# Two mixers interleaved head by head, and small weights fetched from scratch: a change to a hybrid encoder block

## The chip, the cores and the metric

The kernel runs on the 8 cores of one Trainium2 chip. Each core computes 2 of the 16 sequences, with the same program and without talking to the others. The time is device microseconds of the slowest core. Engines are named as in the profile: PE is TensorE's matmul, PEld its weight load, DVE is VectorE, ACT is ScalarE, POOL is GpSimd, and SP is SyncE, which here only issues DMAs.

## What is computed

One block of an encoder over x (16, 2048, 1024): two token mixers on one normalised input, merged through sigmoid gates, one output projection, then a gated feed-forward layer with a causal convolution of width 3, and a last norm. The reference, cut:

```python
u = rmsnorm(x, g_mix[l])
z = u @ w_in[l]
za, zq, zf, zi, zg, zga, zgb = jnp.split(z, splits, axis=-1)
ya = s5_mixer(za, ...)      # 32 groups of 64 complex states: x_t = L x_{t-1} + B u_t ; y_t = Re(C x_t) + D u_t
ya = jax.nn.gelu(ya)
ya = ya * jax.nn.sigmoid(ya @ w_glu[l] + b_glu[l])
yb = hgrn2_mixer(zq, zf, zi, zg, lb_all[l], hg_norm_gain[l])   # 4 heads, S_t = diag(f_t) S_{t-1} + (1-f_t) i_t^T
m = jax.nn.sigmoid(zga) * (ya @ w_pa[l]) + jax.nn.sigmoid(zgb) * (yb @ w_pb[l])
x = x + m @ w_out[l]
x = x + conv_ffn(rmsnorm(x, g_ffn[l]), w_up[l], w_conv[l], b_conv[l], w_down[l])
```

## The kernel before

A core works through 8 blocks of 512 tokens (2 sequences of 4). A preamble of about 250 us makes the small S5 matrices (Bm, Cm, T1, T2) on VectorE, while POOL's DMAs convert the large weights to bf16 into a scratch in HBM, `wscratch`, as 28 groups of [128, 8, 512]. Groups 0 to 4 are w_in's columns for za, zq, zf, zi and zg, 5 and 6 those of the gate zga, 7 and 8 those of zgb, 9 and 10 w_out, 11 to 21 w_up, 22 to 27 w_down. `wfetch(gid)` brings a group of 1 MB into the next of three buffers wbuf0 to wbuf2 in turn; it is a DMA of the SP queue, which takes its DMAs strictly in the order of the program and stops at the first that must wait. A fetch waits until TensorE has read the group that was in its buffer, three fetches back. w_glu, w_pa and w_pb are not among the groups: they are loaded once and stay in SBUF (24 KB per partition).

A block has these stages.
- Projections: five groups, each 4 outputs of 8 matmuls of 512 columns.
- The mixer, over i = 0 to 3, that is over 4 heads of HGRN2 and 4 quarters of S5. `h_A` prepares a head (Ln, a scan, two Exp, products, four transposes, four score matmuls, mask); `h_B` runs 8 chunks of 64 tokens, each a round from VectorE (state Sf) over ScalarE (copy to Sb) to TensorE; `h_C` normalises the head, with a matmul against ones. `s5_A` has 64 matmuls of 64 columns on 32 rows of the array (operand Bm) and 8 scans on VectorE into Vs; `s5_B` has 24 VectorE operations, of which the last but one is the cast to LSb; `s5_C` has 128 matmuls of 64 columns on 32 columns of the array (operand Cm), which read Vs and LSb, then one addition on VectorE and GELU on ScalarE.
- GLU: 16 matmuls with w_glu. Merge: 8 outputs (two halves of 4), each 8 matmuls with zga's weights, 4 with w_pa, 8 with zgb's, 4 with w_pb. Then w_out, with `norm_tile` of each of the 4 token tiles behind it, and `norm_to_uT` (32 transposes and 8 copies).
- Up projection: 11 groups g, 22 m, each m two outputs; ScalarE makes two copies of each and one Silu, VectorE four convolution steps and a product. Then the norm of the next block's x, already fetched to `xn`, and then the down projection.

Order: `Interleave` runs several Python functions as chains that are switched after each recorded operation, so each engine's queue has their operations in turn. Every engine then runs its queue in order, waiting on semaphores. The loop around the mixer is

```python
for i in range(4):
    Interleave([lambda i=i: s5_A(i), lambda i=i: h_A(i)]).run()
    Interleave([lambda i=i: s5_B(i), lambda i=i: h_B(i)]).run()
    Interleave([lambda i=i: s5_C(i), lambda i=i: h_C(i)]).run()
```

There are 8 PSUM banks, handed out in turn by `nbank`, which passes over banks that are held.

Of the kernel before, what the change touches and what calls it, by code (L numbers as in the profile page):

```python
# [19 lines left out]
DM = 1024  # L20
# [212 lines left out]
def build_program(nblk=NBLK, nseq=2, dbg=False):  # L233
# [18 lines left out]
    NG = 28  # L252
# [5 lines left out]
    with ctx:  # L258
# [41 lines left out]
        ARENA_KB = 96  # L300
# [10 lines left out]
        Vs = B_(88, [128, 4, 2, NT], BF16)  # L311
# [219 lines left out]

        def wfetch(gid, kts=8):
# [61 lines left out]
        for idx, (s, bi) in enumerate(blocks):  # L594
            if True:
# [40 lines left out]
                def h_A(h):  # L636
                    lbc = lbv[:, h:h + 1]
# [31 lines left out]
                def h_B(h):  # L669
                    bo = nbank(hold=True)  # L670
# [12 lines left out]
                    kv(1)  # L683
                    for c in range(8):
# [10 lines left out]
                        if c + 2 < 8:  # L695
                            kv(c + 2)
# [24 lines left out]
                def s5_A(i):  # L721
                    jz = i
                    for pl in range(2):
                        bks = [nbank(hold=True) for _ in range(4)]
                        for b in range(8):
                            for jl in range(4):
                                q = jl
                                T(C("matmul", pb[bks[jl]][:, b::8], lhsT=Bm[32 * q:32 * q + 32, jz, b, pl, :],
                                    rhs=zaT.a[32 * q:32 * q + 32, jz, b::8], start=(b == 0), stop=(b == 7), tile_position=(32 * q, 0)),
                                  r=["Bm"] + zaT.k(jz), w=[pbk(bks[jl])], sig=(b == 7))  # L730
                        for jl in range(4):
                            V(C("tensor_tensor_scan", out=Vs.a[:, jl, pl], data0=mask8, data1=pb[bks[jl]][:], initial=0.0, op0=ALU.mult, op1=ALU.add),
                              r=[pbk(bks[jl]), "cst"], w=Vs.k(jl))
                            held.discard(bks[jl])
# [43 lines left out]
                def s5_C(i):  # L778
                    jz = i
# [40 lines left out]
                wga = [None, None]  # L820
                for half in range(2):
                    wga = wfetch(5 + half)
                    wgb = wfetch(7 + half)
                    for m in range(4):
                        ct = half * 4 + m
                        b1 = nbank()
                        mm_fm(b1, wga, m, uT)
                        A(C("activation", out=siga.a, in_=pb[b1][:], func=AF.Sigmoid), r=[pbk(b1)], w=siga.k())
                        b2 = nbank()
                        for kt in range(4):  # L830
                            T(C("matmul", pb[b2][:], lhsT=wpa[:, kt, ct * 128:(ct + 1) * 128], rhs=yaT.a[:, kt], start=(kt == 0), stop=(kt == 3)),
                              r=["wpa"] + yaT.k(kt), w=[pbk(b2)], sig=(kt == 3))
                        V(C("tensor_tensor", out=t1.a, in0=pb[b2][:], in1=siga.a, op=ALU.mult), r=[pbk(b2)] + siga.k(), w=t1.k())
                        b3_ = nbank()
                        mm_fm(b3_, wgb, m, uT)
                        A(C("activation", out=sigb.a, in_=pb[b3_][:], func=AF.Sigmoid), r=[pbk(b3_)], w=sigb.k())
# [156 lines left out]
```

How the kernel before makes its waits and increments, by code:

```python
                def body(engine, e=e):  # L120
                    seen = {}
                    for ins in self.q[e]:
                        for ev in ins["deps"]:
                            if ev[0] == "e" and ev[1] == e and e == "tensor":
                                continue
                            sem, val = resolve(ev)
                            k = id(sem)
                            if seen.get(k, 0) >= val:
                                continue
                            seen[k] = val
                            engine.wait_ge(sem, val)
                        if ins["kind"] == "op":
                            r = ins["fn"](engine)
                            if ins["sig"]:
                                r.then_inc(self.sem[e], 1)
                        elif ins["kind"] == "dma":
                            engine.dma_start(out=ins["out"], in_=ins["in_"]).then_inc(ins["sem"], 16)
```

## Time and profile before

| | |
|---|---|
| median of 3 runs | 3710.93 us (3640.19 to 3811.06) |
| the profiled execution | 3641.86 us, span 3640.3 us on its slowest core |
| PE busy | 2181.0 us (60%) |
| DVE busy | 2008.4 us (55%) |
| ACT busy | 1368.7 us (38%) |
| chain that ended last | PE 48%, DVE 25%, issue 12%, ACT 12%, DMA 2% |

The spans of the 8 cores are 3625.8 to 3640.3 us, with a mean granted TensorE clock of 0.787 to 0.790. Busy shares are averages over stages with different limits, so they say little by themselves; the chain's shares say which engine the end of the program hangs on, and "issue" in it is time for which the profile shows nothing that was waited for. Nearly every instruction is recorded by one helper (line 202), so groups are told apart by their operands: sb_Bm is s5_A, sb_Cm is s5_C, sb_Sf and sb_Sb are the state of h_B, wbuf is a fetched group.

### The profile page before, as it was taken

How to read it: one execution, taken by the hardware profiler on the slowest of the kernel's cores; microseconds unless marked ns; L12 is line 12 of the kernel's file. 1: busy time of each engine (PE TensorE's matmuls, PEld its weight loads, DVE VectorE, ACT ScalarE, POOL GpSimd, SP SyncE). 2: the span in 40 equal slices, each digit the busy share in tenths (PEclk: the TensorE clock that was granted, in tenths of full speed). 3: DMA queues.
4: the chain of work that ended last, by engine and by line, in shares of the span. 5: the costliest groups of instructions: out<-in, count | busy, mean ns of one | idle time of the engine just before them, and what ended most of it. 6: DMA issues, size and time to landing. Idle time of an engine off the chain costs nothing.

```text
span 3640.3 us, 49045 instructions; the slowest of 8 cores (3625.8 to 3640.3 us)
## 1 busy us (share of the span) xinstructions
PE 2181.0 (60%) x15264; PEld 1069.4 (29%) x15264; DVE 2008.4 (55%) x3215; ACT 1368.7 (38%) x2295; POOL 256.8 (7%) x815
## 2 busy tenths in 40 slices
PE   0005379733977359753788349773697438783497
PEld 0002134321433134321334124331343214341243
DVE  6864648255463646446482655646473563826556
ACT  1023227322472226422373225622274224722254
POOL 1020002000010001000020000100010000200011
PEclk9997589855988579875899559885798659995699
DMA  9987024300323004220233003230043102340033
GB/s 139 103 134 124 1 70 148 125 24 1 118 107 141 1 24 153 108 82 1 93 125 139 9 1 129 103 134 1 24 162 107 74 1 93 125 148 1 1 128 122
DMA packets 84511, 302.21 MB, mean 83 GB/s; under 512 B 5664, under 2 KB 45728, under 8 KB 57632
## 3 DMA queue, kind: packets, MB, share of 16 engines
q1 hardware_dynamic: 37872, 250.80, 19.4%
q0 software_dynamic: 46384, 48.27, 8.8%
q8 instruction: 128, 2.10, 0.2%
q14 instruction: 127, 1.04, 0.1%
HBM read 313.76 MB, written 45.61 MB: 99 GB/s over the span
## 4 chain that ended last, share of the span: by engine, by line
PE 48%; DVE 25%; issue 12%; ACT 12%; DMA 2%; DVEq 1%; ACTq 0%; SPq 0%; POOL 0%; POOLq 0%
PE ps_pb L202 48%; DVE sb_arena L202 23%; ACT sb_arena L202 7%; ACT L202 3%; DVE sb_Sf L202 1%; DMA sb_wbuf<-wscratch 1%; DVEq L131 1%; ACT sb_Sb L202 1%; DVE sb_LS L202 1%; ACT sb_stat L202 0%; DMA sb_arena<-s5b 0%; DVE sb_Bm L202 0%; DVE sb_Cm L202 0%; ACTq L131 0%; DMA sb_arena<-x 0%
## 5 line engine op out<-in xcount | busy, mean ns | idle before, releaser
L202 PE MATMUL ps_pb<-sb_arena,sb_wbuf 128*128 128x512 bf16 x4864 | 1082.9, 381 | 0.4 <-DMA sb_wbuf<-wscratch 0.4
L202 PEld LDWEIGHTS ps_pb<-sb_arena,sb_wbuf 128*128 128x128 bf16 x4864 | 478.0, 98 | 577.3 <-issue 12.0
L202 ACT ACTIVATE sb_arena<-ps_pb 128x512 bf16<-128x512 f32 (+2 forms) x704 | 412.8, 593 | 471.8 <-PE ps_pb L202 462.4
L202 DVE SCALAR_TENSOR_TENSOR sb_arena<-sb_arena,sb_pv 128x512 f32<-128x512 bf16 x704 | 513.7, 749 | 70.3 <-ACT sb_arena L202 33.0
L202 PE MATMUL ps_pb<-sb_identb,sb_arena 128*128 128x128 bf16 x640 | 94.4, 287 | 749.7 <-ACT sb_arena L202 468.5
L202 ACT ACTIVATE sb_arena<-sb_arena 128x512 bf16<-128x512 f32 (+4 forms) x417 | 300.5, 729 | 599.1 <-PE ps_pb L202 294.8
L202 DVE TENSOR_TENSOR sb_arena<-sb_arena 128x512 bf16<-128x512 bf16 (+6 forms) x717 | 423.4, 591 | 147.9 <-ACT sb_arena L202 83.4
L202 PE MATMUL ps_pb<-sb_wbuf,sb_arena 128*128 128x512 bf16 x2176 | 483.3, 383 | 10.3 <-DMA sb_wbuf<-wscratch 7.4
L202 DVE TENSOR_TENSOR sb_arena<-ps_pb,sb_arena 128x512 f32<-128x512 f32 (+1 forms) x256 | 177.1, 692 | 515.7 <-PE ps_pb L202 510.3
L202 PE MATMUL ps_pb<-sb_arena,sb_Sb 128*128 128x64 bf16 x224 | 47.4, 212 | 513.2 <-ACT sb_Sb L202 513.2
L202 ACT ACTIVATE sb_Sb<-sb_Sf 128x128 bf16<-128x128 f32 x224 | 69.7, 311 | 754.7 <-DVE sb_Sf L202 601.6
L202 ACT ACTIVATE sb_arena<-ps_pb,sb_pv 128x512 f32<-128x512 f32 (+1 forms) x448 | 337.9, 757 | 31.8 <-PE ps_pb L202 15.9
L202 ACT ACT_TABLE_LOAD x132 | 169.4, 1283 | 362.9 <-DVE sb_arena L202 185.9
L202 PEld LDWEIGHTS ps_pb<-sb_wbuf,sb_arena 128*128 128x128 bf16 x2176 | 214.0, 99 | 274.0 <-issue 25.9
L202 PEld LDWEIGHTS ps_pb<-sb_identb,sb_arena 128*128 128x128 bf16 x640 | 62.7, 127 | 780.4 <-issue 767.0
L202 DVE TENSOR_TENSOR_SCAN sb_arena<-sb_cst,ps_pb 128x512 bf16<-128x512 f32 x256 | 287.6, 1196 | 0.0
L202 POOL COPY sb_hprev<-sb_arena 128x2 bf16<-128x2 bf16 x352 | 118.6, 337 | 1378.3 <-ACT sb_arena L202 1378.3
L202 PE MATMUL ps_pb<-sb_arena,sb_Bm 32*128 32x64 bf16 x2048 | 146.3, 288 | 71.9 <-DVE sb_arena L202 71.9
L202 PEld LDWEIGHTS ps_pb<-sb_arena,sb_Sb 128*128 128x128 bf16 x224 | 23.3, 104 | 546.9 <-issue 546.9
L202 POOL COPY sb_arena<-sb_hprev 128x2 bf16<-128x2 bf16 x352 | 70.9, 201 | 1273.2 <-DVE sb_arena L202 1272.1
L202 PE MATMUL ps_pb<-sb_arena 64*128 64x128 bf16 (+1 forms) x512 | 130.8, 284 | 38.6 <-DVE sb_arena L202 38.2
L202 DVE TENSOR_TENSOR sb_arena<-sb_T,sb_arena 128x256 f32<-128x256 bf16 x256 | 132.2, 516 | 24.8 <-DVE sb_arena L202 2.4
(65 smaller groups left out, 1379.8 us busy)
## 6 DMA issues: line engine op xcount, KB each, us to landing
sb_wbuf<-wscratch SPq DMA_DIRECT2D x208, 1024.0 KB, 5.0
sb_arena<-x SPq DMA_DIRECT2D x32, 512.0 KB, 8.2
out<-sb_arena POOLq DMA_DIRECT2D x32, 512.0 KB, 8.4
sb_wbuf<-wscratch SPq DMA_DIRECT2D x16, 768.0 KB, 4.2
wscratch<-w_up POOLq DMA_DIRECT2D x22, 512.0 KB, 7.6
wscratch<-w_in POOLq DMA_DIRECT2D x9, 1024.0 KB, 70.4
wscratch<-w_down POOLq DMA_DIRECT2D x4, 1024.0 KB, 56.3
wscratch<-w_out POOLq DMA_DIRECT2D x2, 1024.0 KB, 78.3
```

Source lines behind the costliest of these rows:

```text
L131: engine.wait_ge(sem, val)
L202: return lambda e: getattr(e, name)(*a, **k)
```

## The change

1. The mixer's loop is pipelined over heads: s5_A(0) and h_A(0) run ahead, then each iteration interleaves four chains: s5_B(i) with s5_C(i) behind it, h_B(i) with h_C(i) behind it, s5_A(i+1), and h_A(i+1). What A leaves for B and C (Vs, ebt, Kh, sT) is held twice, in an arena that is 12 KB larger. s5_A takes two banks at a time instead of four, h_B makes its kv product one chunk ahead instead of two.
2. w_glu, w_pa and w_pb become groups 28, 29 and 30 of the scratch and are fetched in every block; their conversion stands last among POOL's. The merge is two passes over the 8 outputs, first sigmoid(zga) with w_pa into mT, then sigmoid(zgb) with w_pb added to it.
3. The next block's four `norm_tile` move from behind the up projection to its g = 7.

```diff
-        Vs = B_(88, [128, 4, 2, NT], BF16)
+        Vsb = [B_(88, [128, 4, 2, NT], BF16), B_(96, [128, 4, 2, NT], BF16)]
...
+        P.dma("gpsimd", ws_d[28][:, 0:4, :], w_glu_d.rearrange("(kt p) c -> p kt c", p=128), writes=[("ws", 28)])
...
-                    kv(1)
...
-                        if c + 2 < 8:
-                            kv(c + 2)
+                        if c + 1 < 8:
+                            kv(c + 1)
...
-                        bks = [nbank(hold=True) for _ in range(4)]
-                        for b in range(8):
-                            for jl in range(4):
+                        for j0 in (0, 2):
+                            bks = {jl: nbank(hold=True) for jl in (j0, j0 + 1)}
+                            for b in range(8):
+                                for jl in (j0, j0 + 1):
...
+                Interleave([lambda: s5_A(0), lambda: h_A(0)]).run()
                 for i in range(4):
-                    Interleave([lambda i=i: s5_A(i), lambda i=i: h_A(i)]).run()
-                    Interleave([lambda i=i: s5_B(i), lambda i=i: h_B(i)]).run()
-                    Interleave([lambda i=i: s5_C(i), lambda i=i: h_C(i)]).run()
+                    chains = [lambda i=i: (s5_B(i), s5_C(i)), lambda i=i: (h_B(i), h_C(i))]
+                    if i < 3:
+                        chains += [lambda i=i: s5_A(i + 1), lambda i=i: h_A(i + 1)]
+                    Interleave(chains).run()
+                wgl = wfetch(28, kts=4)
...
-                for half in range(2):
-                    wga = wfetch(5 + half)
-                    wgb = wfetch(7 + half)
-                    for m in range(4):
+                for pas, (gw, gg, ysrc, sbuf_) in enumerate(((29, 5, yaT, siga), (30, 7, ybT, sigb))):
+                    wp_ = wfetch(gw)
+                    for half in range(2):
+                        wg_ = wfetch(gg + half)
+                        for m in range(4):
...
                     wu = wfetch(11 + g)
+                    if more and g == 7:
+                        for tt_ in range(4):
+                            norm_tile(tt_, xn)
...
                 if more:
-                    norm_to_uT(GM, xn)
+                    norm_to_uT(GM, xn, tiles_done=True)
```

How the order moves is seen at two places. The first is TensorE's queue in the mixer, from the end of a head on. Before, s5_C (Cm) and the s5_A (Bm) behind it stand in long runs:

```order
L202 MATMUL ps_pb<-sb_arena,sb_Sb 128x64 x2
L202 MATMUL ps_pb<-sb_arena 128x128
L202 MATMUL ps_pb<-sb_arena,sb_Cm 32x64 x2
L202 MATMUL ps_pb<-sb_arena,sb_onesb 128x512
L202 MATMUL ps_pb<-sb_arena,sb_Cm 32x64 x126
L202 MATMUL ps_pb<-sb_arena,sb_Bm 128x64 x9
```

In the changed kernel the same queue has, from the first s5_C matmul of an iteration on:

```order
L202 MATMUL ps_pb<-sb_arena,sb_Cm 32x64
L202 MATMUL ps_pb<-sb_arena 128x128
L202 MATMUL ps_pb<-sb_arena,sb_Bm 128x64
L202 MATMUL ps_pb<-sb_arena,sb_Cm 32x64
L202 MATMUL ps_pb<-sb_arena 128x128
L202 MATMUL ps_pb<-sb_arena,sb_Bm 128x64
L202 MATMUL ps_pb<-sb_arena,sb_Cm 32x64
L202 MATMUL ps_pb<-sb_arena,sb_Bm 128x64
```

The s5_C of head i and the s5_A of head i+1 now take turns, one matmul each, for 48 and 43 of them, and only the last 80 or so of s5_C stand in a row.

The second is the SP queue over the mixer and the merge (the x rows fetch the next block's input). Before, these are groups 5, 7, 6, 8, 9 and 10 in turn:

```order
L137 DMA sb_wbuf2<-wscratch 128x4096
L137 DMA sb_wbuf0<-wscratch 128x4096
L137 DMA sb_wbuf1<-wscratch 128x4096
L137 DMA sb_wbuf2<-wscratch 128x4096
L137 DMA sb_wbuf0<-wscratch 128x4096
L137 DMA sb_wbuf1<-wscratch 128x4096
L137 DMA sb_arena<-x 128x1024 x4
```

In the changed kernel, groups 28, 29, 5, 6, 30, 7, 8, 9 and 10:

```order
L137 DMA sb_wbuf2<-wscratch 128x2048
L137 DMA sb_wbuf0<-wscratch 128x4096
L137 DMA sb_wbuf1<-wscratch 128x4096
L137 DMA sb_wbuf2<-wscratch 128x4096
L137 DMA sb_wbuf0<-wscratch 128x4096
L137 DMA sb_wbuf1<-wscratch 128x4096
L137 DMA sb_wbuf2<-wscratch 128x4096
L137 DMA sb_wbuf0<-wscratch 128x4096
L137 DMA sb_wbuf1<-wscratch 128x4096
L137 DMA sb_arena<-x 128x1024 x4
```

Group 30 goes into wbuf0 where 29 was, and 9 into wbuf0 where 30 was; the groups behind them in the queue go into the other two buffers.

## Rows read from the trace of the kernel before

**Rows 1.** Stretches of block 3: mixer, then merge with output projection
```profile
core 3: us, PE busy (x) PEld busy (x) DVE busy (x) ACT busy (x) POOL busy (x), PEclk, DMA share, GB/s
1154.50:1326.10 171.60, 55.23 (x888) 33.12 (x887) 108.38 (x196) 38.57 (x71) 0.71 (x1) 0.54 0.02 7
1326.10:1400.00 73.90, 64.23 (x308) 29.93 (x309) 25.78 (x40) 29.96 (x48) 0.00 (x0) 0.98 0.32 114
```

**Rows 2.** Timeline of DVE, heads 0 and 1: start, us, operation, [idle before it]
```profile
1157.83 1.22 DVE L202 TENSOR_TENSOR_SCAN sb_arena<-sb_cst,sb_arena 128x512 f32<-128x512 f32 x1
...
1166.22 8.99 DVE L202 TENSOR_TENSOR_SCAN sb_arena<-sb_cst,ps_pb 128x512 bf16<-128x512 f32 x8
1175.38 1.32 DVE L202 TENSOR_TENSOR sb_arena<-sb_T,sb_arena 128x256 f32<-128x256 bf16 x2 [0.17 <-DVE sb_arena L202]
...
1187.45 0.43 DVE L202 CAST sb_arena<-sb_LS 128x512 bf16<-128x512 f32 x1
...
1195.69 0.75 DVE L202 SCALAR_TENSOR_TENSOR sb_arena<-sb_arena,sb_pv,ps_pb 128x512 f32<-128x512 bf16 x1
...
1244.02 0.41 DVE L202 TENSOR_SCALAR sb_arena<-sb_arena,sb_lbv 128x512 bf16<-128x512 bf16 x1 [4.29 <-ACT sb_arena L202]
```

**Rows 3.** Timeline of PE, head 0: a change of shape, and runs of one shape
```profile
1162.39 0.28 PE L202 MATMUL ps_pb<-sb_arena,sb_Bm 32*128 32x64 bf16 x1
1162.61 0.29 PE L202 MATMUL ps_pb<-sb_identb,sb_arena 128*128 128x128 bf16 x1
...
1168.69 1.08 PE L202 MATMUL ps_pb<-sb_arena,sb_Bm 32*128 32x64 bf16 x29 [0.84 <-DVE sb_arena L202]
...
1192.37 3.21 PE L202 MATMUL ps_pb<-sb_arena,sb_Cm 128*32 128x64 bf16 x126
```

**Rows 4.** Timeline of PE in the moments where s5_C ends, heads 0 and 1
```profile
1195.34 0.24 PE L202 MATMUL ps_pb<-sb_arena,sb_Cm 128*32 128x64 bf16 x2
1195.52 0.28 PE L202 MATMUL ps_pb<-sb_arena,sb_Bm 32*128 32x64 bf16 x4
...
1238.56 0.30 PE L202 MATMUL ps_pb<-sb_arena,sb_Cm 128*32 128x64 bf16 x2
1238.80 0.39 PE L202 MATMUL ps_pb<-sb_arena,sb_Bm 32*128 32x64 bf16 x5
```

**Rows 5.** Timeline of DVE, ACT and PE at the end of the up projection
```profile
1055.27 0.69 DVE L202 TENSOR_TENSOR sb_arena<-sb_arena 128x512 bf16<-128x512 bf16 x1
1066.90 0.69 DVE L202 TENSOR_TENSOR sb_arena<-sb_arena 128x512 bf16<-128x512 bf16 x1 [0.17 <-DVE sb_arena L202]
...
1065.30 1.58 ACT L202 ACTIVATE sb_arena<-sb_arena 128x512 bf16<-128x512 f32 x2 [0.80 <-DVE sb_arena L202]
...
1070.23 0.27 PE L202 MATMUL ps_pb<-sb_identb,sb_arena 128*128 128x128 bf16 x1 [15.99 <-ACT sb_arena L202]
...
1078.86 3.20 PE L202 MATMUL ps_pb<-sb_identb,sb_arena 128*128 128x128 bf16 x29 [2.61 <-ACT sb_arena L202]
1081.89 38.15 PE L202 MATMUL ps_pb<-sb_wbuf,sb_arena 128*128 128x512 bf16 x176
```

**Rows 6.** Stretch at the end of head 0, columns as in rows 1
```profile
1195.30:1195.60 0.30, 0.30 (x18) 0.16 (x12) 0.30 (x1) 0.00 (x0) 0.00 (x0) 1.00 0.00 0
```

**Rows 7.** The page's DMA issues: count, KB each, median us to landing
```profile
sb_wbuf<-wscratch SPq DMA_DIRECT2D x208, 1024.0 KB, 5.0
```

**Rows 8.** Timeline of PE: waits for a fetched group, and a start after rest
```profile
936.89 1.89 PE L202 MATMUL ps_pb<-sb_arena,sb_wbuf 128*128 128x512 bf16 x8 [0.21 <-DMA sb_wbuf<-wscratch]
...
958.41 12.25 PE L202 MATMUL ps_pb<-sb_wbuf,sb_arena 128*128 128x512 bf16 x56 [1.04 <-DMA sb_wbuf<-wscratch]
...
976.76 13.59 PE L202 MATMUL ps_pb<-sb_arena,sb_wbuf 128*128 128x512 bf16 x56
```

**Rows 9.** DMA issues between 930 and 950 us, columns as in rows 7
```profile
sb_wbuf<-wscratch SPq DMA_DIRECT2D x2, 1024.0 KB, 6.5
```

**Rows 10.** A stretch with three fetches and x under way, columns as in rows 1
```profile
956.00:962.00 6.00, 4.66 (x22) 1.88 (x20) 2.13 (x4) 0.74 (x1) 0.00 (x0) 1.00 0.99 300
```

More of the change, by code:

```diff
@@ L352, in nbank @@
                     break
+                tries += 1
+                if tries % NPB == 0:
+                    assert Interleave.current is not None and tries < 100000, "PSUM banks exhausted"
+                    Interleave.current.switch()
             if hold:
@@ L721, in s5_A @@
                 def s5_A(i):
+                    Vs = Vsb[i % 2]
                     jz = i
                     for pl in range(2):
[L724 to L734 removed]
+                        for j0 in (0, 2):
+                            bks = {jl: nbank(hold=True) for jl in (j0, j0 + 1)}
+                            for b in range(8):
+                                for jl in (j0, j0 + 1):
+                                    q = jl
+                                    T(C("matmul", pb[bks[jl]][:, b::8], lhsT=Bm[32 * q:32 * q + 32, jz, b, pl, :],
+                                        rhs=zaT.a[32 * q:32 * q + 32, jz, b::8], start=(b == 0), stop=(b == 7), tile_position=(32 * q, 0)),
+                                      r=["Bm"] + zaT.k(jz), w=[pbk(bks[jl])], sig=(b == 7))
+                            for jl in (j0, j0 + 1):
+                                V(C("tensor_tensor_scan", out=Vs.a[:, jl, pl], data0=mask8, data1=pb[bks[jl]][:], initial=0.0, op0=ALU.mult, op1=ALU.add),
+                                  r=[pbk(bks[jl]), "cst"], w=Vs.k(jl))
+                                held.discard(bks[jl])
                 def s5_B(i):
+                    Vs = Vsb[i % 2]
                     js = slice(4 * i, 4 * i + 4)
@@ L819, in build_program @@
                         dbg_out(zaT.a[:, i_], zaT.k(i_))
-                wga = [None, None]
-                for half in range(2):
-                    wga = wfetch(5 + half)
-                    wgb = wfetch(7 + half)
-                    for m in range(4):
[L825 to L836, printed above, removed]
-                        b4 = nbank()
-                        for kt in range(4):
-                            T(C("matmul", pb[b4][:], lhsT=wpb[:, kt, ct * 128:(ct + 1) * 128], rhs=ybT.a[:, kt], start=(kt == 0), stop=(kt == 3)),
-                              r=["wpb"] + ybT.k(kt), w=[pbk(b4)], sig=(kt == 3))
-                        V(C("tensor_tensor", out=sigb.a, in0=pb[b4][:], in1=sigb.a, op=ALU.mult), r=[pbk(b4)] + sigb.k(), w=sigb.k())
-                        V(C("tensor_tensor", out=mT.a[:, ct], in0=t1.a, in1=sigb.a, op=ALU.add), r=t1.k() + sigb.k(), w=mT.k(ct))
@@ new lines, in build_program @@
+                for pas, (gw, gg, ysrc, sbuf_) in enumerate(((29, 5, yaT, siga), (30, 7, ybT, sigb))):
[3 more added lines that the diff above has]
+                        for m in range(4):
+                            ct = half * 4 + m
+                            b1 = nbank()
+                            mm_fm(b1, wg_, m, uT)
+                            A(C("activation", out=sbuf_.a, in_=pb[b1][:], func=AF.Sigmoid), r=[pbk(b1)], w=sbuf_.k())
+                            b2 = nbank()
+                            for kt in range(4):
+                                T(C("matmul", pb[b2][:], lhsT=wbuf[wp_][:, 2 * kt + half, m * 128:(m + 1) * 128], rhs=ysrc.a[:, kt], start=(kt == 0), stop=(kt == 3)),
+                                  r=[("wb", wp_)] + ysrc.k(kt), w=[pbk(b2)], sig=(kt == 3))
+                            if pas == 0:
+                                V(C("tensor_tensor", out=mT.a[:, ct], in0=pb[b2][:], in1=sbuf_.a, op=ALU.mult), r=[pbk(b2)] + sbuf_.k(), w=mT.k(ct))
+                            else:
+                                V(C("tensor_tensor", out=t1.a, in0=pb[b2][:], in1=sbuf_.a, op=ALU.mult), r=[pbk(b2)] + sbuf_.k(), w=t1.k())
+                                V(C("tensor_tensor", out=mT.a[:, ct], in0=t1.a, in1=mT.a[:, ct], op=ALU.add), r=t1.k() + mT.k(ct), w=mT.k(ct))
```

28 lines of the change are left out of this document (15 added, 13 removed).

## The prediction

> **What bounds the kernel now.** I first cut block 3 of 8 into its stages. In the merge TensorE is the bound: 64.23 of 73.90 us busy at granted clock 0.98; in the mixer before it (171.6 us) nobody is full: TensorE 55, VectorE 108, ScalarE 39 us busy, clock 0.54 [rows 1]. In the up projection VectorE sets the pace: from one of the 22 m to the next it takes 3.88 us (1055.27 to 1066.90 is three of them), while TensorE has been through with its matmuls since 1054.24 and stands still for 15.99 us [rows 5]. So the mixer has to be read as a chain, head by head. In head 0 VectorE begins h_A's scan at 1157.83 and the 8 scans of s5_A at 1166.22, reaches at 1187.45 the cast that releases the s5_C matmuls, and starts the addition of s5_C at 1195.69 (over at 1196.44) [rows 2]. Between heads it idles 4.29 us (before 1244.02) [rows 2], because GELU with a table load before and behind it stands on ScalarE ahead of the next head's Ln. B and C of head 0 are 1175.2 to 1196.4, 21.2 us. With four such and 20.8 for A of head 0 (1154.5 to 1175.2), a full head is (171.6 - 20.8 - 21.2) / 3 = 43.2 us. VectorE works 27 us of it, so 16 us a head is the most that pipelining can win.
>
> **Part 1, heads pipelined.** Three Interleave runs per head become one of four chains, in which A of head i+1 goes along with B and C of head i. No work is removed. What decides is the order that results on each engine; I walked the middle iteration with the durations of the rows. Zero is the end of the addition of the head before.
> - VectorE up to the cast: the s5_B work with five state updates between takes 12.7 us now (1175.2 to 1187.9) [rows 2]. Added are six h_A operations, one scan of 1.22 [rows 2] and five of at most 0.69 (that is what one of this size takes [rows 5]), starting a little into one another: 4.1; and two s5_A scans at 8.99 / 8 = 1.12: 2.2 [rows 2]. Ln is still behind GELU and two loads: of the 4.3 us two operations of 0.66 cover 1.3, and 2.9 stay. About 1.0 is waited for TensorE, whose queue stands in front of the transposes until h_A has made their input at 12 us. Sum 22.9 us until the cast.
> - TensorE behind the cast: its queue holds 98 more matmuls (43 of s5_A, 48 of s5_C, 7 of h_B and h_C), nearly each of another array shape than the one before, then 80 of s5_C alone. In a row of their own, 29 of s5_A go in 1.08 us and 126 of s5_C in 3.21 [rows 3]. But across a change of shape the next starts 0.22 us after the one before (1162.39, 1162.61) [rows 3]; from s5_C to s5_A it is 0.23 to 0.24 (1238.56 to 1238.80) at half clock and 0.17 to 0.18 (1195.34 to 1195.52) [rows 4] at clock 1.00 [rows 6]. That is 95 changes x 0.215 = 20.4, the 80 alone 2.0, the ones-matmul 0.4: 22.8 us at half clock. At full clock 95 x 0.163 + 1.5 = 17.0; for s5_A to s5_C, which is in no row at either clock, I take the 0.22 of s5_A to the 128x128 kind, and 0.06 less at full clock, as in the other direction. Since the s5_C burst of 3 us already brought the clock up at its end [rows 3, 6], this longer stretch should have it for its later half: 19.2 (17.0 to 22.8).
> - The addition of s5_C and its latency: 0.9.
> One pipelined iteration is 22.9 + 19.2 + 0.9 = 43.0 us (40.8 to 46.6), against 43.2 now. The s5_A and s5_C matmuls, which took 2 and 3 us, now take as long as what was to be hidden.
>
> The Trainium skill (TensorEngine Tiling, Key Properties) says that changing the tiling mode, not just the tile, drains the engine; this speaks against the change, since it would hold between s5_A and s5_C too. No run so far shows that pair. If it holds, the sum is the one here; if it doesn't, it is that of rival 1.
>
> The whole mixer: A of head 0 is 20.8 now; scans can start after two banks instead of four and go ahead of the mask, about 1.3 less: 19.5. The first pipelined iteration is 2.9 shorter (its Ln waits for no GELU). The last (B and C of head 3) stays 21.2: its ones-matmul still stands ahead of most of s5_C. 19.5 + 3 x 43.0 - 2.9 + 21.2 = 166.8 against 171.6: **-4.8 us** per block.
>
> **Part 2, small weights through the rotating buffers.** Three fetches more per block go over SP into three buffers, and the merge runs in two passes. Its matmuls, activations and VectorE operations stay as many. What moves is when a buffer comes free. w_pa (group 29) is held through all of pass 0; w_pb (30) takes its buffer, so it can only be issued when the pass is over, and groups 7 and 8 stand behind it on SP. TensorE's next matmul needs 7. Likewise group 9 takes w_pb's buffer and is issued when pass 1 is over, with 10 behind it; the output projection needs both within 2 us. Now only the last two fetches are a little late: waits of 0.21 and 1.04 us, 1.3 in all [rows 8].
> The price: one fetch takes 5.0 us to land [rows 7], two issued 2.6 us apart have a median of 6.5 [rows 9], and 1 MB more at the 300 GB/s of a busy stretch [rows 10] is 3.5. So of two issued together the first lands after some 5.4 (5.0 to 6.0) and the second after 8.0 (7.0 to 8.5). After such a rest TensorE starts at half clock: 56 matmuls took 13.59 us [rows 8], and at the 0.216 each of 176 in 38.15 [rows 5] they would take 12.1, so 1.5 more. Pass boundary 8.0 + 1.5, output projection 5.4 + 1.5, less the 1.3 of now: **+15.1 us** per block (12.7 to 16.5). Nothing covers it: TensorE is the bound there and takes its queue in order.
>
> **Part 3, norm of the next block inside the up projection** (at g = 7, in 7 blocks). Removed: ScalarE's norm behind the last m, from 1065.84 until the transposes at 1078.86, during which TensorE and VectorE idle [rows 5]. Added: the same 12.8 us between m = 13 and 14. VectorE has some 1.7 us of work left when ScalarE turns to the norm, and starves; ScalarE needs 1.3 for the next m's first input; so VectorE's end moves from 1067.6 by about 12.7 to 1080.3. VectorE is the pace here and cannot make it up. TensorE is 13 us ahead and loses nothing. The transposes are then already done, and the down projection starts at 1079.3 instead of 1081.89: 2.5 less. But the run of 29 transposes [rows 5] that brought the clock up is spread now, and the first matmuls cost 1.5 to 3 more. The norm is not hidden, since it stops the engine that feeds the pace-maker: **0 us** (-1.5 to +2).
>
> **Preamble.** Reads of 5 MB go from the front of POOL's queue to behind w_down's conversion; the first one is needed after the first mixer. 0 (-5 to +5 in all).
>
> **Sum**, against the profiled execution's own 3641.9 us: 8 x (-4.8 + 15.1) = +82, rounded down for the preamble's lighter start, so **3720 us**. The three runs shown spread from 3640 to 3811 with a median of 3711; the profiled one agrees with the lowest, and it is that kind that I forecast.
>
> **Rivals.**
> 1. Between s5_A and s5_C a change of shape costs nothing. Then VectorE bounds the iteration: 22.9, three updates 1.0, six scans 6.7, h_C 1.4, the addition 0.8, latency 0.7: 33.5. Mixer 138.3, -33.3; 8 x (-33.3 + 15.1) = -146: 3496 us, **faster**. It is over 2% faster only if an iteration stays below 36.5. For it: VectorE has 16 us idle per head. Against: each change of shape in the rows shows the gap [rows 3, 4]. 0.15.
> 2. TensorE has full clock nearly throughout and the changes go at 0.14: 39.5 us an iteration, mixer 156.3, which eats up the merge's price: 3640 us, **same**. For it: from 12 us on it hardly rests. Against: the mixer's mean clock of 0.54 [rows 1], in spite of stretches of such alternation. 0.20.
> 3. The norm's stop starves TensorE too, as its refill goes at half clock: +3 on 7 blocks, 3741 us. 0.05.
>
> **From this to the numbers.** About 2% (73 us) is what a measurement of this kernel can tell. The forecast case has 0.60: iterations of 41 to 46.6 and a merge of 12.7 to 16.5 give 3655 to 3815; of it 0.38 lie above 3715 and 0.22 below. With the rivals: faster 0.15, same 0.42, slower 0.43. The range 3610 to 3815 leaves out rival 1 and a little above.
>
> **What would show it.** After the change: two new waits of TensorE for wbuf in each block, about 8 and 5 us, some 105 us in all; in the mixer long alternations of s5_A and s5_C matmuls 0.15 to 0.24 us apart, iterations near 43 us, and TensorE's busy time there up by over half; the up projection 12 us longer, and no gap of 16 us behind it. The prediction is wrong if iterations are under 38 us, if the merge's waits for DMA are below 8 us a block, or if the up projection with its tail is over 4 us shorter.

## The result, and the profile after

The changed kernel takes 3815.4 us (median of 10 executions; the profiled one 3813.9, span 3812.1) and is **slower**: ratio to the kernel before 1.047, interval [1.046, 1.049]. I had forecast 3720 us, a loss of 78 us, and put the upper end of my range at 3815; the loss is 172 us. Some executions of most kernels here, this one too, take a few per cent longer with one half of the chip at a lower clock; ratios are over the others, and where few of these were left I give the profiled execution.

The same stages of block 3, mixer, merge with output projection, up projection, and the stretch until the down projection (columns as in rows 1):

```profile
core 4: us, PE busy (x) PEld busy (x) DVE busy (x) ACT busy (x) POOL busy (x), PEclk, DMA share, GB/s
1214.70:1389.00 174.30, 105.76 (x881) 54.78 (x884) 104.28 (x194) 38.35 (x71) 0.45 (x1) 0.51 0.02 7
1389.00:1476.80 87.80, 67.65 (x303) 30.33 (x304) 27.02 (x42) 29.10 (x47) 0.00 (x0) 0.91 0.35 132
1476.80:1565.00 88.20, 78.76 (x348) 35.18 (x353) 63.92 (x92) 70.07 (x117) 16.54 (x74) 0.93 0.34 120
1565.00:1580.30 15.30, 4.05 (x33) 2.40 (x32) 13.91 (x20) 11.59 (x20) 3.47 (x13) 0.69 0.14 52
```

Against [rows 1]: with the same number of matmuls TensorE's busy time in the mixer has nearly doubled (55.23 to 105.76 us), the granted clock has fallen from 0.54 to 0.51, and the mixer is longer, not shorter. The merge stage is 14 us longer with TensorE's busy time up by only 3.4 us. I marked the stages by the first and last matmul of each kind and averaged the blocks 1 to 6 of the slowest core, for every kernel in the same way (us):

| kernel | mixer | merge + output | up | until down | down + next input | a block | first block |
|---|---|---|---|---|---|---|---|
| before | 171.3 | 72.0 | 76.8 | 28.2 | 73.4 | 421.7 | 424.4 |
| after | 174.4 | 88.3 | 88.2 | 15.4 | 74.5 | 440.9 | 456.4 |
| difference | +3.1 | +16.3 | +11.4 | -12.8 | +1.1 | +19.2 | +32.0 |

With the 5.0 us by which the first block starts later, the 32.0 of the first, 6 x 19.2 and the 19.2 of the last block (which ends at its down projection) this is 171; the two profiled executions differ by 172.

**Mixer.** VectorE's cast that releases s5_C and the addition that ends it, for two pipelined iterations, and what VectorE waits for in the first (timeline of DVE, columns as in rows 2):

```profile
1251.60 0.42 DVE L202 CAST sb_arena<-sb_LS 128x512 bf16<-128x512 f32 x1
...
1266.68 2.33 DVE L202 TENSOR_TENSOR_SCAN sb_arena<-sb_cst,ps_pb 128x512 bf16<-128x512 f32 x2 [2.83 <-PE ps_pb L202]
...
1273.62 2.33 DVE L202 TENSOR_TENSOR_SCAN sb_arena<-sb_cst,ps_pb 128x512 bf16<-128x512 f32 x2 [4.61 <-PE ps_pb L202]
...
1276.41 0.75 DVE L202 SCALAR_TENSOR_TENSOR sb_arena<-sb_arena,sb_pv,ps_pb 128x512 f32<-128x512 bf16 x1 [0.46 <-PE ps_pb L202]
...
1297.76 0.42 DVE L202 CAST sb_arena<-sb_LS 128x512 bf16<-128x512 f32 x1
...
1322.57 0.75 DVE L202 SCALAR_TENSOR_TENSOR sb_arena<-sb_arena,sb_pv,ps_pb 128x512 f32<-128x512 bf16 x1 [0.46 <-PE ps_pb L202]
```

From addition to addition it is 46.2 us (1276.41 to 1322.57), and 45.8 for the next. What TensorE does meanwhile (timeline of PE, the second of these iterations):

```profile
1306.82 0.28 PE L202 MATMUL ps_pb<-sb_arena,sb_Bm 32*128 32x64 bf16 x1 [1.79 <-DVE sb_arena L202]
...
1312.02 0.28 PE L202 MATMUL ps_pb<-sb_arena,sb_Bm 32*128 32x64 bf16 x1
1312.23 0.29 PE L202 MATMUL ps_pb<-sb_arena,sb_Cm 128*32 128x64 bf16 x1
1312.45 0.28 PE L202 MATMUL ps_pb<-sb_arena,sb_Bm 32*128 32x64 bf16 x1
...
1320.04 2.43 PE L202 MATMUL ps_pb<-sb_arena,sb_Cm 128*32 128x64 bf16 x82
```

One s5_A matmul, one s5_C matmul, 0.21 and 0.22 us apart, again and again. Over all such pairs of the core the medians are 0.213 from s5_A to s5_C (1032 pairs) and 0.220 the other way (864). The run of 82 at the end takes 2.43 us, 0.03 each. And the clock: in 8 us of the first iteration in which TensorE is never idle by the records, in the run behind them, and in the second iteration from the wait at 1306.82 to the end (columns as in rows 1):

```profile
1266.00:1274.00 8.00, 8.00 (x47) 3.70 (x50) 2.71 (x3) 0.00 (x0) 0.00 (x0) 0.50 0.00 0
1274.00:1276.30 2.30, 2.30 (x83) 2.10 (x78) 1.95 (x2) 0.00 (x0) 0.00 (x0) 0.50 0.04 7
1306.90:1322.40 15.50, 15.50 (x146) 8.13 (x146) 6.11 (x6) 1.23 (x2) 0.00 (x0) 0.50 0.01 2
```

It stays at 0.50, the lower of its two levels (1.2 GHz), and so it does in every stretch of this mixer from 1234 us on; the mean of 0.51 comes from its start. In the kernel before, too, the clock did not rise in each run of s5_C. In head 0 the run of 126 took 3.21 us [rows 3] and the clock at its end was 1.00 [rows 6]; in head 1 the same run took 3.60 us and the clock at its end was 0.52 (timeline of PE, then a stretch):

```profile
1235.27 3.60 PE L202 MATMUL ps_pb<-sb_arena,sb_Cm 128*32 128x64 bf16 x126
```

```profile
1238.50:1238.90 0.40, 0.40 (x19) 0.20 (x12) 0.03 (x1) 0.00 (x0) 0.00 (x0) 0.52 0.00 0
```

**Merge.** The timeline of PE in this stage, and the line of the waits (engine and operation, what it waited for: us in total, times, the longest):

```profile
1393.09 7.03 PE L202 MATMUL ps_pb<-sb_arena,sb_wbuf 128*128 128x512 bf16 x24 [2.73 <-ACT sb_arena L202]
1400.49 18.51 PE L202 MATMUL ps_pb<-sb_arena,sb_wbuf 128*128 128x512 bf16 x83 [0.37 <-DVE sb_arena L202]
1426.54 23.04 PE L202 MATMUL ps_pb<-sb_arena,sb_wbuf 128*128 128x512 bf16 x94 [7.54 <-DMA sb_wbuf<-wscratch]
1454.74 15.66 PE L202 MATMUL ps_pb<-sb_wbuf,sb_arena 128*128 128x512 bf16 x63 [5.16 <-DMA sb_wbuf<-wscratch]
```

```profile
PE ps_pb L202 <- DMA sb_wbuf<-wscratch: 106.8, 17, 9.3
```

Here are the two new waits, 7.54 us at the boundary of the passes and 5.16 before the output projection.

**Norm.** ScalarE's norm of the next block inside the up projection, and VectorE's timeline there:

```profile
1535.96 1.28 ACT L202 ACT_TABLE_LOAD   x1
...
1546.45 1.15 ACT L202 ACTIVATE sb_arena<-sb_arena,sb_stat 128x1024 bf16<-128x1024 f32 x1
```

```profile
1548.85 3.13 DVE L202 SCALAR_TENSOR_TENSOR sb_arena<-sb_arena,sb_pv 128x512 f32<-128x512 bf16 x4 [12.41 <-ACT sb_arena L202]
```

VectorE starves for 12.41 us while ScalarE makes the norm. What is won behind the up projection (12.8) is lost in it (11.4) and in the down projection (1.1), whose first matmuls run at a granted clock of 0.50.

### The profile page after: what moved, and what is told of

It is laid out like the page before. It is cut to its first block, busy times and chain, and to the rows that moved or that the text cites. A ratio compares the mean times of both kernels' runs of the same rounds, so it can differ in the third digit from the quotient of the medians.

```text
span 3812.1 us, 48531 instructions; the slowest of 8 cores (3796.4 to 3812.1 us)
## 1 busy us (share of the span) xinstructions
PE 2637.0 (69%) x15065; PEld 1247.8 (33%) x15264; DVE 1991.8 (52%) x3215; ACT 1379.8 (36%) x2309; POOL 255.7 (7%) x817
## 4 chain that ended last, share of the span: by engine, by line
PE 52%; DVE 15%; issue 11%; ACT 10%; DMA 7%; another core or an unknown queue 4%; DVEq 1%; POOL 0%; ACTq 0%; SPq 0%; POOLq 0%
PE ps_pb L202 52%; DVE sb_arena L202 14%; ACT sb_arena L202 7%; DMA wscratch<-w_up 3%; DMA sb_wbuf<-wscratch 3%; ACT L202 2%; DMA wscratch<-w_in 1%; DVE sb_Sf L202 1%; ACT sb_Sb L202 1%; DVEq L131 1%; ACT sb_stat L202 0%; DVE sb_LS L202 0%; DMA wscratch<-w_pb 0%; POOL wscratch L137 0%
## 5 line engine op out<-in xcount | busy, mean ns | idle before, releaser
L202 PE MATMUL ps_pb<-sb_arena,sb_wbuf 128*128 128x512 bf16 x5377 | 1239.2, 390 | 166.6 <-ACT sb_arena L202 88.5
L202 PEld LDWEIGHTS ps_pb<-sb_arena,sb_wbuf 128*128 128x128 bf16 x5504 | 548.5, 100 | 851.3 <-issue 244.4
L202 ACT ACTIVATE sb_arena<-ps_pb 128x512 bf16<-128x512 f32 (+1 forms) x704 | 412.3, 592 | 559.3 <-PE ps_pb L202 467.1
L202 PE MATMUL ps_pb<-sb_wbuf,sb_arena 128*128 128x512 bf16 x2136 | 499.7, 395 | 57.7 <-DMA sb_wbuf<-wscratch 44.2
L202 PE MATMUL ps_pb<-sb_arena,sb_Bm 32*128 32x64 bf16 x2048 | 439.5, 284 | 55.7 <-DVE sb_arena L202 55.7
L202 DVE TENSOR_TENSOR_SCAN sb_arena<-sb_cst,ps_pb 128x512 bf16<-128x512 f32 x256 | 299.1, 1207 | 241.3 <-PE ps_pb L202 241.0
L202 PE MATMUL ps_pb<-sb_arena,sb_Cm 128*32 128x64 bf16 x4096 | 391.4, 311 | 9.2 <-ACT sb_arena L202 9.2
L202 PEld LDWEIGHTS ps_pb<-sb_arena,sb_Cm 128*32 128x32 bf16 x4096 | 183.0, 139 | 130.1 <-issue 3.5
L202 PEld LDWEIGHTS ps_pb<-sb_arena,sb_Bm 32*128 32x128 bf16 x2048 | 163.2, 102 | 187.2 <-issue 35.7
```

Source lines behind the costliest of these rows:

```text
L202: return lambda e: getattr(e, name)(*a, **k)
```

## The experiments

First each part of the change alone on the kernel before, then variants of the part that disappointed, of the merge, and of the whole. Expectations are quoted as written ahead of each run.

**Part 1 alone: four chains, weights resident.** The second buffers of Vs, ebt, Kh and sT lie in an arena of 98 KB, so that w_glu, w_pa and w_pb can stay where they are (they take 4 + 8 + 8 = 20 KB per partition, not the 24 said above).

```
-        ARENA_KB = 96
+        ARENA_KB = 98
+        Vsb = [B_(88, ...), B_(79, ...)]     # ebts, Khs, sTs: 52/96, 57/87, 58/64
+        (h_A, h_B, s5_A, s5_B, s5_C, nbank and the loop around them as in the change)
```

> The kernel before with the pipelining of heads alone (arena laid out so that the doubled buffers fit beside the resident weights; merge, fetches and norm as before). Theory A (a change of array shape between s5_A and s5_C costs TensorE about 0.215 us each, at half clock): the mixer goes from 171.5 to about 174.4 us in each of 8 blocks, as in the changed kernel, so about +23 us, ratio near 1.006. Rival (the pipelining is a gain by itself and loses only through the fetches or the larger arena): mixer under 165 us, ratio under 0.985.

Measured: 3679.6 us, ratio 1.010 [1.008, 1.012]. The mixer is 174.3 us, as in the whole change; the merge stage 74.3, 2.3 longer. Its first 8 us show why, here and in the kernel before, in this order (columns as in rows 1):

```profile
1337.30:1345.30 8.00, 4.59 (x20) 1.71 (x16) 2.38 (x4) 4.41 (x5) 0.00 (x0) 0.78 0.00 0
```

```profile
1326.10:1334.10 8.00, 5.28 (x23) 2.24 (x23) 0.99 (x3) 5.26 (x6) 0.00 (x0) 1.00 0.00 1
```

The granted clock is 0.78 where it was 1.00: behind the new mixer, TensorE rests for 3.25 us until 1341.50 and then goes on with w_glu at 0.50 until 1344. So the pipelining by itself, far from being a gain, costs 1.0%, which is little but clear of the interval.

**Part 2 alone: streamed weights, two passes.**

```
+        (NG = 31, the DMAs that fill groups 28 to 30, wfetch(28), the merge in two passes)
-        (wglu, wpa, wpb in SBUF; the mixer and its three Interleave runs stay)
```

> The changed kernel with the mixer's loop and the place of the norm of before: small weights through the rotating buffers and the merge in two passes alone. Theory: two waits of TensorE for wbuf per block, some 7.5 and 5.2 us, and half clock behind each; the stage from GLU to the norm is 16 us longer than before in each block, plus 10 to 16 us once in the first block, where POOL's copy of x stands behind the added conversions: +140 to +147 us, ratio 1.038 to 1.041. Rival (the merge is longer because two passes lengthen the work itself): the same time but without DMA waits.

Measured: 3792.5 us, ratio 1.041 [1.039, 1.044]. The mixer is 171.5 us as before, the merge stage 87.4 (+15.4), TensorE waits 108.4 us for wbuf. The first block has 35.3 us more than before: 16.3 in its mixer, 17.9 in its merge stage. Most of the loss is here.

**Part 3 alone: norm inside the up projection.**

```
                     wu = wfetch(11 + g)
+                    if more and g == 7:
+                        for tt_ in range(4):
+                            norm_tile(tt_, xn)
```

> The kernel before with the next block's norm at g = 7 alone. Theory: the up projection is 12 us longer and the gap behind it 13 us shorter, 7 times; -7 to +5 us in all, ratio 0.998 to 1.001. Rival (the norm is hidden in ScalarE's slack): 7 times -10 or more, ratio under 0.98.

Measured: 3647.0 us, ratio 1.000 [0.999, 1.001]. Up projection 88.3 (+11.5), behind it 15.5 (-12.7), down 74.9 (+1.5). The three parts add: 1.010 + 1.041 + 1.000 - 2 = 1.051, against 1.047 measured for the whole.

**Handing over after 16 matmuls instead of one.** Part 1 alone, but s5_A and s5_C let the other chains in only after every 16th matmul.

```
-        if Interleave.current is not None:
+        if Interleave.current is not None and sw:
             Interleave.current.switch()
 s5_A:  sw=((2 * b + jl - j0) % 16 == 15)
 s5_C:  sw=((4 * cnt + q) % 16 == 15)
```

> p1, but the chains of s5_A and s5_C hand over only after 16 matmuls, so the same matmuls stand in runs of 16 of one shape and some 95 changes of shape per iteration become about 25. Theory A: 70 changes fewer at 0.215 are 15 us less per iteration, until VectorE becomes the bound at 31 to 35 us; mixer 133 to 148 us, ratio 0.92 to 0.95. Rival (the iteration is long because of half clock, or because of the round trips between VectorE, ScalarE and TensorE in the four chains): an iteration stays above 41 us, ratio above 0.985.

Measured: 3459.2 us, ratio 0.949 [0.947, 0.951]. The same matmuls in the same four chains, and the mixer falls from 174.3 to 144.1 us. With s5_A, s5_C and all the rest counted as three kinds, a matmul follows one of another kind 67 times in it instead of 398.

**After 4 matmuls.** The same with 4 for 16.

> Pipelining alone, on the kernel before, with s5_A and s5_C handing over to the other chains only after each fourth matmul instead of after each. Handing over each time took 3679.6 us (1.010), after each 16th 3459.2 (0.949). Theory (the price is the number of changes of array shape on TensorE, 398 in one block's mixer with single steps and 67 with steps of 16, each 0.21 to 0.22 us): with steps of 4 there are some 140, so about four fifths of the gain come back, ratio 0.958 to 0.966. Rival (the gain with 16 came from another order of the work on VectorE, which shifts little by little with the step): about half, 0.975 to 0.985. Should it be as fast as with 16 or faster (up to 0.950), the changes that are left are hidden behind VectorE, which is then the bound in the head.

Measured: 3382.8 us, ratio 0.931 [0.925, 0.937], mixer 136.3, 146 changes of kind. Neither of the two sums: it is the third case, faster than with 16. The fewest changes do not give the shortest mixer. The windows of one mixer each, with 16 and with 4:

```profile
1107.90:1252.00 144.10, 50.83 (x875) 34.45 (x881) 101.05 (x192) 35.88 (x67) 0.39 (x1) 0.56 0.02 8
```

```profile
1094.90:1231.30 136.40, 60.44 (x881) 33.30 (x884) 101.37 (x193) 37.94 (x70) 0.45 (x1) 0.55 0.03 9
```

With 4 TensorE is busy 10 us longer, as its changes want, and the mixer is still shorter. What differs is when h_C comes (its last product on VectorE, with 16 and with 4):

```profile
1196.15 0.75 DVE L202 SCALAR_TENSOR_TENSOR sb_arena<-ps_pb,sb_pv,sb_arena 128x512 f32<-128x512 f32 x1 [6.01 <-ACT sb_arena L202]
```

```profile
1175.67 0.75 DVE L202 SCALAR_TENSOR_TENSOR sb_arena<-ps_pb,sb_pv,sb_arena 128x512 f32<-128x512 f32 x1 [3.48 <-ACT sb_arena L202]
```

With 16 it waits 6.0 us for ScalarE and with 4 3.5, and an iteration takes 37.4 and 34.5 us (from cast to cast). That the earlier h_C is what makes the difference is read from this and not tested. So two things play: changes of shape, and how finely the chains are mixed. These two runs alone do not part them, since long steps also bring s5_A's matmuls ahead of the cast. The next one does.

**The same order, one shape.** Part 1 alone with steps of one matmul, every queue in the same order. s5_A's matmuls are given the array shape of s5_C's; each then fills 32 of its 128 output rows, and the others are left out.

```
-  T(matmul, pb[bks[jl]][:, b::8], lhsT=Bm[32*q:32*q+32, jz, b, pl, :],
-    rhs=zaT.a[32*q:32*q+32, jz, b::8], ..., tile_position=(32*q, 0))
+  T(matmul, pb[bks[jl]][32*q:32*q+32, b::8], lhsT=Bm[:, jz, b, pl, 32*q:32*q+32],
+    rhs=zaT.a[:, jz, b::8], ..., tile_position=(0, 32*q))
```

> Pipelining alone with steps of one matmul, the order on every engine exactly as in that run (3679.6 us, 1.010), but the 64 matmuls of s5_A are given the array shape of s5_C's: 128 rows and 32 columns of the array instead of 32 rows and 128 columns. Their number and their 64 moving columns stay; what they compute is wrong (each fills only 32 of its 128 output rows). It tells apart what handing over after 4 or 16 matmuls did not: there both the number of changes of shape fell and s5_A's matmuls moved ahead of the cast. Theory (the change of shape is what costs): of the 93 changes behind the cast those between s5_A and s5_C go, some 15 to 20 with h_B and h_C stay; 179 matmuls at about 0.03 and 18 changes at 0.22 are 9 us instead of 24, so an iteration is 33 to 38 us against 45.9 and the ratio 0.92 to 0.96. Rival (the order costs: 43 matmuls of s5_A and their scans standing behind the cast, whatever their shape): iterations of 43 to 46, ratio 1.00 to 1.01.

Measured: 3425.8 us in the profiled execution and 3428.7 in another, against 3640.5 and 3643.3 of the kernel before beside them, 0.941. The mixer is 142.9 us instead of 174.3. Timelines of PE and DVE:

```profile
1183.27 0.29 PE L202 MATMUL ps_pb<-sb_arena,sb_Bm 128*32 128x64 bf16 x1
1183.27 0.29 PE L202 MATMUL ps_pb<-sb_arena,sb_Cm 128*32 128x64 bf16 x1
1183.27 0.29 PE L202 MATMUL ps_pb<-sb_arena,sb_Bm 128*32 128x64 bf16 x1
```

```profile
1176.41 0.42 DVE L202 CAST sb_arena<-sb_LS 128x512 bf16<-128x512 f32 x1
...
1190.84 0.72 DVE L202 SCALAR_TENSOR_TENSOR sb_arena<-sb_arena,sb_pv,ps_pb 128x512 f32<-128x512 bf16 x1
```

From s5_A to s5_C the median is now 0.005 us (100 pairs of this mixer), where it was 0.213; the other way it is 0.042 (82 pairs), where it was 0.220. Both together are what two matmuls of a run of one kind take. From the end of the cast to the addition it is 14.0 us (1176.83 to 1190.84), where part 1 alone has 24.4 (1292.52 to 1316.91), and in these stretches there are 17 changes of shape instead of 93. From cast to cast it is 35.3 (1141.09 to 1176.41) instead of 45.9. The granted clock is hardly another, 0.55 against 0.50 behind the cast. Nor is it the form of s5_A's weights, which the edit also changes: with the old one 29 in a row went in 1.08 us [rows 3]. The order is the same, the number of matmuls too, so the change of shape is shown to be the cause. The Trainium skill (TensorEngine Tiling (Array Packing), Key Properties) says the same: a new tiling mode drains the engine, another tile of the same mode does not. In s5_C the column position moves at each matmul, and they stay 0.03 apart.

**Another cut of the chains.** Steps of 16; s5_B, h_B and h_A(i+1) run together, then s5_A(i+1), s5_C and h_C.

```
-  chains = [(s5_B(i), s5_C(i)), (h_B(i), h_C(i)), s5_A(i + 1), h_A(i + 1)]
+  Interleave([s5_B(i), h_B(i), h_A(i + 1)]).run()
+  Interleave([s5_A(i + 1), s5_C(i), h_C(i)]).run()
```

> Steps of 16 as before, and another cut of the four chains: first s5_B(i), h_B(i) and h_A(i+1) together, then s5_A(i+1), s5_C(i) and h_C(i) together. With steps of 16 and all four chains together one iteration takes 37.3 us, of which VectorE idles about 12 (6.0 before h_C's last product, 2.8 before the addition of s5_C, 1.6 before a state update), because all 8 scans of s5_A are spent before the cast and nothing is left for VectorE while TensorE makes the 128 matmuls of s5_C. Theory: with the scans (9 us) lying beside s5_C the iteration falls to 31 to 34 us, 3 x 3 to 6 us a block, ratio 0.925 to 0.938. Rival: the iteration stays at 37 because ScalarE's chain (GELU, table loads, Ln) and h_A's own chain of waits set it: 0.945 to 0.955, with new idle of VectorE behind ScalarE in the first group.

Measured: 3335.3 us (3302.7 to 3335.3 in the three executions that the ratio takes), ratio 0.912 [0.906, 0.917], the fastest of all and better than I had expected. Mixer 127, cast to cast 31.3. VectorE's long idle behind the cast is filled with scans:

```profile
1098.25 0.42 DVE L202 CAST sb_arena<-sb_LS 128x512 bf16<-128x512 f32 x1
...
1108.84 2.32 DVE L202 TENSOR_TENSOR_SCAN sb_arena<-sb_cst,ps_pb 128x512 bf16<-128x512 f32 x2
1111.09 0.72 DVE L202 SCALAR_TENSOR_TENSOR sb_arena<-sb_arena,sb_pv,ps_pb 128x512 f32<-128x512 bf16 x1
...
1129.57 0.42 DVE L202 CAST sb_arena<-sb_LS 128x512 bf16<-128x512 f32 x1
```

**w_pa resident, the rest of part 2.**

```
+        wpa = sbt("wpa", [128, 4, DM], BF16)
-                    wp_ = wfetch(gw)
+                    wp_ = wfetch(gw) if pas == 1 else None
```

> Part 2 alone (streamed small weights, two merge passes), but with w_pa kept resident as in the kernel before; only w_glu and w_pb are streamed. Work and passes are those of part 2 alone, which took 3792.5 us, 1.041 of the kernel before. Theory: the merge's price is TensorE standing for a fetch that can only be issued once a held buffer is free, 9.3 us at the pass boundary and 5 us before the output projection. With w_pa out of the rotation the fetches of pass 1 stand one slot earlier and the long stop is gone: 7 to 10 us less a block, 3715 to 3735 us, ratio 1.020 to 1.025; the stop before the output projection stays, since group 9 still takes the buffer of w_pb. Rival: the second pass itself costs the time (more DMA traffic, VectorE's extra order); then hardly anything is won, 1.035 to 1.041.

Measured: 3721.4 us, ratio 1.021 [1.019, 1.023]; merge stage 79.3 us against 87.4. The second pass is still there, the wait at its start is not, and the line of the waits halves (8 waits instead of 18; 51.6 us instead of 108.4):

```profile
PE ps_pb L202 <- DMA sb_wbuf<-wscratch: 51.6, 8, 7.3
```

The timeline of PE has the 96 matmuls of pass 1 without the wait before them, and the output projection:

```profile
1384.62 20.88 PE L202 MATMUL ps_pb<-sb_arena,sb_wbuf 128*128 128x512 bf16 x96
1412.40 16.05 PE L202 MATMUL ps_pb<-sb_wbuf,sb_arena 128*128 128x512 bf16 x64 [6.90 <-DMA sb_wbuf<-wscratch]
```

So 8 of the merge's 15 us are the fetch behind the buffer that pass 0 holds. The other 7 are left where group 9 is late, 6.5 us a wait, and TensorE starts at the lower clock behind it; these I have not taken away in a run.

**The small weights converted later.** The whole change, with the DMAs that convert w_glu, w_pa and w_pb issued on POOL behind the copy of the first normed block.

```
         norm_to_uT(GM, xn)
         xn_to_xt()
+        (the five DMAs into groups 28 to 30)
```

> The changed kernel with one thing moved: the DMAs that convert w_glu, w_pa and w_pb are issued on POOL's queue behind the copy of the first normed block instead of ahead of it. In the changed kernel that copy starts at 344.95 us, behind an 84.5 us wait of POOL for them, and VectorE idles 6.5 us at 346 for it; the first block takes 456 us against 424 before, of which merge and mixer price of a later block explain only 19. Theory: this wait is the rest; the first block falls by 8 to 16 us and all others stay: 3799 to 3808 us, ratio 1.043 to 1.045 against 1.0473 of the changed kernel. Rival: the first mixer is longer since it runs beside the conversions' own traffic, which this does not change: 3813 to 3816.

Measured: 3816.3 us, ratio 1.046 [1.045, 1.048], against 1.047 [1.046, 1.049]: no difference that can be told, and not the 8 to 16 us that I expected. Yet the place is right. In the changed kernel POOL and VectorE show (timelines of POOL and of DVE)

```profile
331.77 0.71 POOL L137 DMA_DIRECT2D wscratch<-w_pa  x1 [84.54 <-DMA wscratch<-w_pa]
...
344.95 4.06 POOL L202 COPY sb_arena<-sb_arena 128x1024 f32<-128x1024 f32 x4
```

```profile
346.26 3.31 DVE L202 TENSOR_TENSOR_SCAN sb_arena<-sb_cst,sb_arena 128x256 f32<-128x256 f32 x1 [6.50 <-POOL sb_arena L202]
```

and with the move this wait is gone: the first mixer takes 174.2 to 174.6 us on all eight cores, where it took 177.7 to 188.5. But on the slowest core what was won came back in merge stages: 96.3 us in the first block, 89.3 on average later (88.3 before the move). Four cores had no such longer merges and were through 15 to 19 us earlier than the slowest; TensorE waits 102.2 to 106.6 us for wbuf on them and 110.7 to 115.7 us on the others. This is not of the move. In all 13 executions of the two kernels that enter the ratios, one core of each pair 0 and 1, 2 and 3, 4 and 5, 6 and 7 is 9 to 18 us behind its neighbour, and which of the two it is changes from one execution to the next; the profiled execution of the kernel before has it too (9.6 to 10.8 us). The quicker cores of the pairs won 2.7 us by the move (3797.1 to 3794.4 on average in the profiled executions), and the time of the kernel is that of the slowest. Why one core of a pair gets its fetches later was not found out.

**The whole change, after 4 matmuls.**

> The changed kernel whole (pipelined heads, streamed weights, norm inside the up projection), with one thing different: s5_A and s5_C hand over to the other chains after each fourth matmul. Theory (in the changed kernel two things cost and they add: the changes of array shape in the mixer and the late fetches in the merge): the mixer falls from 174 to 136 us as in the pipelining alone, merge stage 88, up projection 88, gap 15 stay; 3815 - 8 x 38 = 3510 us, and by the ratios 0.9312 + 1.0408 - 1 + 0 = 0.972 (0.965 to 0.980). Rival (the parts meet: the fetches for the merge have less time to land, or the clock at the merge's start is lower after a shorter mixer): merge stage over 91 us and a ratio over 0.980.

Measured: 3537.3 us, ratio 0.970 [0.968, 0.972]. Mixer 136.3, merge stage 90.3. One flag per matmul turns the change from 4.7% slower to 3.0% faster; the sum by the parts was 0.972.

**The whole change, the other cut.**

> The changed kernel whole with steps of 16 and the cut of the chains in which s5_A(i+1) lies beside s5_C(i) and h_C(i) (alone on the kernel before: 3335 us, 0.912). Theory, the same sum: mixer 127, merge stage 88; 0.9118 + 0.0408 = 0.953 (0.945 to 0.961), some 3470 us, so still slower than the pipelining alone with the small weights left resident. Rival as for the other run: over 0.965, with the merge stage longer than 91 us.

Measured: 3466.8 us in the profiled execution and 3497.0 in the next; the first is 0.952 of the 3641.3 that the kernel before took at best beside it. Mixer 127.3, merge stage 90.6. As expected, and 132 us behind the profiled execution of the same cut with resident weights (3334.8), 164 behind its best (3302.7).

## Why the prediction was right, and where not

The sign and the main mechanism came out as forecast, the number did not: the loss is more than twice what I said.

- **What bounds the kernel, and the sign.** Right. In the mixer the s5 matmuls took the time that pipelining was to hide, and the merge paid for its fetches. The forecast case was the likeliest of mine, but I gave slower (0.43) hardly more than same (0.42). Its sum is too small by 94 us.
- **VectorE up to the cast**, said 22.9: 21.0 (from the end of the addition, 1277.16, to the end of the cast, 1298.18). 1.9 too many. This is luck: over three iterations and 8 blocks it hides 46 us of what the next step costs.
- **TensorE behind the cast**, said 19.2 (17.0 to 22.8): 24.4. The count was right, 93 changes of shape and then a run of 82 (said 95 and 80). The price at half clock too: 0.213 and 0.220, said 0.215. **This is the step that failed: "this longer stretch should have it for its later half".** The clock does not rise: it is 0.50 in 15.5 us without a gap in the records, and 0.51 over the whole mixer. I had taken the rise from head 0 alone; head 1 of the same trace, with 0.52 at the end of its run, spoke against it. Had I taken my own bound of 22.8, the iteration would be 46.6, 3.6 more, which is 86 us over three iterations and 8 blocks. The other 1.6 is a wait I had not seen: TensorE stands 1.79 us at 1306.82 behind VectorE.
- **The iteration**, said 43.0 (40.8 to 46.6): 46.2 and 45.8, and 42.8 for the first (said 40.1). The mixer came out at +3.1 for -4.8 said, 7.9 x 8 = 63 us more.
- **Merge**, said +15.1 (12.7 to 16.5): +16.3. The waits are 7.54 and 5.16 for 8.0 and 5.4. The starts at the lower clock are dearer: the records have 94 matmuls in 23.04 us and 63 in 15.66, but the program has 96 and 64, and at 0.216 each these are 2.3 and 1.8 too long, where I had 1.5. That is 15.5 with the 1.3 taken off, as in part 2 alone (+15.4). That the merge also starts at half clock behind the new mixer was in no term; it costs 2.3 in part 1 alone, and in the whole it can be no more than the 0.9 that are left (88.3 against 87.4 of part 2 alone). In all 10 us.
- **Norm**, said 0: -0.2 a block, and part 3 alone 1.000. Right in its parts too: VectorE's end, counted from the start of the up projection, is 13.4 later (said 12.7), and the down projection starts 1.8 earlier (said 2.5).
- **Preamble**, said 0 (-5 to +5), "the first one is needed after the first mixer": failed too. I followed who needs the conversions and not what is queued behind them on POOL. The copy of the first normed block stands there, and a scan of VectorE waits for its buffer. The first block costs 12.8 more than a later one and starts 5.0 later: 18 us. I had also rounded the sum down by 4 for a "lighter start". The move of the conversions took away the mixer's share of this, but did not shorten the whole.
- **The rivals.** Rival 1 (no price for a change of shape) is false, but its 33.5 us for an iteration was close to what was reached without most of the changes: 34.5 with steps of 4, 35.3 with one shape, 31.3 with the other cut. Rival 2 (full clock) is false, rival 3 did not occur.
- **The range.** Its upper end does not follow from its terms. An iteration of 46.6 makes the mixer 6.0 us longer than before, and with 16.5 for the merge that is 3641.9 + 8 x 22.5 = 3822 us, not 3815. The bounds of the merge's terms add up to 13.7 to 16.2, not 12.7 to 16.5.

63 + 10 + 18 + 4 - 1 (the norm, -0.2 in 7 blocks) are the 94 us between 3720 and the 3813.9 of the profiled execution.

## What to carry to other kernels

When chains are interleaved, look at what stands next to what on TensorE: two kinds of small matmuls of different array shape, mixed one by one, cost 0.22 us a change where a run of one shape costs 0.03 a matmul. Mix in steps of a few matmuls, and compare a few step lengths, since steps of 16 were slower than steps of 4 here. A fetch that takes the buffer held by a long pass is late by its whole landing time (here waits of 7.5 and 5.2 us); and a DMA moved to another place in a queue is to be followed to all that stands behind it, not only to its reader.

## What the hardware showed that I had not expected

- TensorE busy without a gap in the records for 15.5 us (matmuls of two shapes in turn, then the run of 82) and the granted clock at 0.50. In the kernel before, the clock rose within the s5_C run of 126 matmuls in head 0 [rows 3, 6], and hardly in the same run of head 1. The Trainium skill (TensorE: Matmul & The Clock Gate, Part 1) sets the clock by how busy TensorE has been recently; busy in the records was not enough here. Whether the time of a change counts as rest no run tested.
- The price of a change depends on the shape and not on the tensor or the position: between s5_A and s5_C 0.005 us and, the other way, 0.042, once both had 128 rows and 32 columns.
- After a wait for a fetch the merge lost 1.8 to 2.3 us to the lower clock, not the 1.5 of [rows 8].
- One core of each pair of neighbours is some 10 to 17 us slower, in the kernel before and in the changed one, and not always the same one.
